# Unsplit float32 weights in six projection blocks, and another order of the head loop, in an encoder trunk

### Which function is being tuned?

```python
def mixer_ab(xn, w_in, w_out, t5_table, ...):
    proj = xn @ w_in                              # 2048 x 4096
    q, k, v, u = jnp.split(proj, [A_WIDTH, 2 * A_WIDTH, 3 * A_WIDTH], axis=-1)
    o_a = dilated_attention(heads(q), heads(k), heads(v), t5_table)       # 8 heads of 128
    y = s5_direction(ug, ..., False) + s5_direction(ug, ..., True) + d_skip * ug
    y = jax.nn.gelu(y.reshape(b, s, B_WIDTH))
    o_b = y * jax.nn.sigmoid(y @ w_glu)           # 1024 x 1024
    return jnp.concatenate([o_a, o_b], axis=-1) @ w_out
```

### What was edited?

Blocks 8 to 13 take no `high` and no `low`. VectorE adds both parts of the input back to one float32 tensor `xf` (which lies where the first two slots of split weights lie), and TensorE multiplies the raw float32 weights with it, one multiplication where there were three; the next load into a slot waits until TensorE has used it. `high` of block 14 waits, in the first two slots, for the end of block 13. The rounds' evictions stand in another place, `store_y` is issued at other pieces of the stream, and VectorE's part of the local kernel moves from blocks 8 and 9 to 10 and 11. In the head loop the operations of ScalarE and VectorE are reordered, one sub of block 14 moves from ahead of the first head's scores into the loop, and subs and gelu are spread over other head steps.

```diff
+J_NAT0, J_NAT1 = 8, 14
...
+def split_subs(n):
+
+
+    return n - min(max(n - 4 * J_NAT0, 0), 4 * (J_NAT1 - J_NAT0))
...
+HEAD_SUBS = [(4 * J_HEADS + 2 * g + 1, 4 * J_HEADS + 2 * g + 2) for g in range(3)] + [(4 * J_HEADS + 7,)]
+HEAD_SUBS += [(4 * J_GLU + 2 * g, 4 * J_GLU + 2 * g + 1) for g in range(4)] + [()]
...
+        xf = at("xf", [P, KT, T], 16 * KB)
...
             def raw_slot(n):
 
                 if n >= 4:
-                    sp.wait_ge(lo_done, n - 3)
+                    if J_NAT0 <= (n - 4) // 4 < J_NAT1:
+                        sp.wait_ge(subs_used, n - 3)
+                    else:
+                        sp.wait_ge(lo_done, split_subs(n - 3))
...
-                    if n == 60 + r:
+                    if n == (56, 57, 58, 60)[r]:
                         store_y(r)
-                    if n == 62 + r:
+                    if n == (58, 59, 61, 62)[r]:
                         load_y(r)
...
             def high(i, j0, jb, s):
                 a.wait_ge(raw_in[s], i * 32 + 16 * (j0 + jb + 1))
-                if not (isinstance(i, int) and j0 + 2 * i + jb == 0):
+                if j0 + jb == J_NAT1 and s < 2:
+                    a.wait_ge(subs_used, 4 * J_NAT1)
+                elif not (isinstance(i, int) and j0 + 2 * i + jb == 0):
                     a.wait_ge(subs_used, i * 8 + (4 * (j0 + jb) + s - 3))
...
-                if j == J_HEADS - 1:
-                    take_round(s)
-
-            for j in range(J_HEADS):
+
+            for j in range(J_HEADS - 1):
+                native = J_NAT0 <= j + 1 < J_NAT1
                 for s in range(3):
-                    high(0, j + 1, 0, s)
+                    if not native:
+                        high(0, j + 1, 0, s)
                     after(j, s)
                 take_tiles(j)
-                high(0, j + 1, 0, 3)
+                if not native:
+                    high(0, j + 1, 0, 3)
                 after(j, 3)
+            for r in range(3):
+                take_round(r)
+            take_tiles(J_HEADS - 1)
+            for s in range(4):
+                high(0, J_HEADS, 0, s)
+            take_round(3)
 
...
+            gelu_tanhs(0)
+
+            for g in range(9):
+                subs = HEAD_SUBS[g]
+                for k, n in enumerate(subs):
+                    if k == 1:
+                        continue
+                    high(0, n // 4 + 1, 0, n % 4)
+                    if n in (4 * J_HEADS + 3, 4 * J_HEADS + 7):
+                        take_tiles(n // 4)
                 if g < HA:
                     probs_high(g, g % 2, pt_a)
-                if g < 4:
-                    for t in (2 * g, 2 * g + 1):
-                        a.wait_ge(gelu_in, t + 1)
-                        nc.scalar.activation(inner[:, t], inner[:, t], ACT.Tanh, scale=GELU_A * GELU_B).then_inc(gelu_tanh, 1)
                 if g + 1 < HA:
                     exps(g + 1, (g + 1) % 2, ss_a, True)
-                if 1 <= g <= HA:
+                if g >= 1:
                     out_high(g - 1, (g - 1) % 2, o_s[:, g - 1, 0, :])
+                if len(subs) > 1 and subs[1] + 4 < 4 * J_OUT0 + 3:
+                    high(0, subs[1] // 4 + 1, 0, subs[1] % 4)
+                if g + 1 < HA:
+                    scale_probs(g + 1)
+                if g < 3:
+                    gelu_tanhs(2 * g + 2)
                 if g == 3:
                     for t in range(NT):
                         a.wait_ge(gelu_out, t + 1)
                         nc.scalar.activation(act[:, NT + t, 0, :], u[:, t], ACT.Copy, scale=0.5).then_inc(y_hi, 1)
-                if g + 1 < HA:
-                    scale_probs(g + 1)
+                m = 2 * (g - 4)
+                if 4 <= g < 8:
+                    take_halves(0, J_GLU + m // 4, 0, glu_group=m // 2 % 2)
                 if g + 2 < HA:
                     head_high(g + 2)
                     a.wait_ge(sc_sum, g + 1)
                     load_bias_a(g + 2)
...
-                if j in (8, 9) and s == 3:
-                    kernel_diagonal(j - 8)
-                if j == J_HEADS - 1:
-                    round_sum(s)
-
-            for j in range(J_HEADS):
-                for s in range(3):
-                    low(0, j + 1, 0, s)
+                if (j, s) == (10, 2):
+                    kernel_diagonal(0)
+                if (j, s) == (11, 2):
+                    kernel_diagonal(1)
+
+            def whole_input():
+
+
+                v.wait_ge(subs_used, 4 * (J_NAT0 - 1) + 2)
+                for m in range(4):
+                    tiles = slice(SUBK * m, SUBK * (m + 1))
+                    tt(xf[:, tiles], act[:, tiles, 0].bitcast(F32), act[:, tiles, 1].bitcast(F32), ALU.add).then_inc(xf_done, 1)
+
+            for j in range(J_HEADS - 1):
+                native = J_NAT0 <= j + 1 < J_NAT1
+                for s in range(4):
+                    if j + 1 == J_NAT0 and s == 2:
+                        whole_input()
+                    if not native:
+                        low(0, j + 1, 0, s)
                     after(j, s)
-                low(0, j + 1, 0, 3)
-                after(j, 3)
+            for r in range(3):
+                round_sum(r)
+            for s in range(4):
+                low(0, J_HEADS, 0, s)
+            round_sum(3)
...
+            head_low(0)
+            head_low(1)
+            low(0, J_HEADS + 1, 0, 0)
+            scores(0, 0, ss_a, bias_a, False)
+            inverse_sums(0, 0)
+            gelu_inner(0)
+            gelu_inner(1)
+            for g in range(9):
+                subs = HEAD_SUBS[g]
+                m = 2 * (g - 4)
+                if subs:
+                    low(0, subs[0] // 4 + 1, 0, subs[0] % 4)
+                if g + 1 < HA:
+                    scores(g + 1, (g + 1) % 2, ss_a, bias_a, False)
                 if g < HA:
                     probs_low(g, g % 2, pt_a)
+                if g + 1 < HA:
+                    inverse_sums(g + 1, (g + 1) % 2)
+                if g >= 1:
+                    out_low(g - 1, (g - 1) % 2, o_s[:, g - 1, 1, :], o_s[:, g - 1, 0, :])
+                if len(subs) > 1 and subs[1] + 4 < 4 * J_OUT0 + 3:
+                    low(0, subs[1] // 4 + 1, 0, subs[1] % 4)
                 if g < 4:
                     gelu_end(2 * g)
                     gelu_end(2 * g + 1)
-                if 1 <= g <= HA:
-                    out_low(g - 1, (g - 1) % 2, o_s[:, g - 1, 1, :], o_s[:, g - 1, 0, :])
-                if g + 1 < HA:
-                    inverse_sums(g + 1, (g + 1) % 2)
-                if g + 2 < HA:
-                    head_low(g + 2)
+                if g < 3:
+                    gelu_inner(2 * g + 2)
+                    gelu_inner(2 * g + 3)
                 if g == 3:
                     for t in range(NT):
                         gelu_low(t)
...
-                pe.wait_ge(lo_done, i * 8 + (4 * (j0 + jb) + s + 1))
+                native = isinstance(i, int) and J_NAT0 <= j0 + jb < J_NAT1
+                if native:
+                    pe.wait_ge(raw_in[s], 16 * (j0 + jb + 1))
+                    if j0 + jb == J_NAT0:
+                        pe.wait_ge(xf_done, s + 1)
+                else:
+                    pe.wait_ge(lo_done, i * 8 + split_subs(4 * (j0 + jb) + s + 1))
                 for k in range(SUBK):
                     kt = SUBK * s + k
+                    if native:
+                        for n in range(2):
+                            cols = slice(n * P, (n + 1) * P)
+                            w, m = (xf[:, kt, cols], raw[:, s, k, :]) if token_major else (raw[:, s, k, cols], xf[:, kt])
+                            last = pe.matmul(psum[:, banks + n, 0:T], w, m, start=(kt == 0), stop=(kt == KT - 1),
+                                             skip_group_check=True)
+                        continue
...
-            v_sub(1)
             pe.wait_ge(y2_done, NROUND)
             scores_a(0)
             for g in range(HA):
-                if g < 3:
-                    v_sub(2 * g + 2)
-                    v_sub(2 * g + 3)
-                if g >= 4:
-                    glu_sub(2 * (g - 4))
-                    glu_sub(2 * (g - 4) + 1)
+                for n in HEAD_SUBS[g]:
+                    if n < 4 * J_GLU:
+                        v_sub(n - 4 * J_HEADS)
+                    else:
+                        glu_sub(n - 4 * J_GLU)
```

More of the change, by code:

```diff
@@ L217, in build @@
         lo_done = sem("lo_done")
+        xf_done = sem("xf_done")
         subs_used = sem("subs_used")
@@ L433, in _ @@
                                     load_bias_c(i * 4 + (p // 12 * 2 + b), b)
-                            sp.wait_ge(lo_done, i * 24 + (4 * j0 + p - 3))
+                            sp.wait_ge(lo_done, i * 24 + split_subs(4 * j0 + p - 3))
                             src = wk[:, SUBK * s:SUBK * (s + 1),
@@ L445, in _ @@
                     for p in range(8):
-                        sp.wait_ge(lo_done, i * 8 + (4 * j0 + p - 3))
```

(28 more changed lines are left out.)

### Where does the old version spend its time?

The page is one execution under the profiler, slowest core; times in us unless marked ns, Lnnn a source line. Parts: engine busy times, 40 slices in busy tenths (PEclk is TensorE's granted clock), DMA queues, the critical chain, the costliest instruction groups (busy, mean ns, idle before and its releaser), DMA issues.

```text
span 2305.9 us, 41100 instructions
## 1 busy us (share of the span) xinstructions
PE 2217.4 (96%) x14291; PEld 1966.6 (85%) x14291; DVE 1580.0 (69%) x2569; ACT 1050.7 (46%) x1497; POOL 168.5 (7%) x154
## 2 busy tenths in 40 slices
PE   6997769999999999999999999999999999999997
PEld 6997668888888888888888888888888888888886
DVE  7799566677567567566677777767756756755765
ACT  7642156544444444444445444545444444444442
POOL 1000000310000000000330000042000000000022
PEclk9999789999999999999999999999999999999999
DMA  8544653667557667666665656555566555666553
GB/s 229 173 126 138 109 164 119 192 191 204 186 183 205 201 187 198 196 185 196 203 201 169 190 170 197 178 182 183 183 199 189 189 187 182 192 197 187 189 187 113
DMA packets 438954, 418.03 MB, mean 181 GB/s; under 512 B 49627, under 2 KB 434859, under 8 KB 438348
## 3 DMA queue, kind: packets, MB, share of 16 engines
q1 hardware_dynamic: 435952, 414.30, 59.3%
q10 hardware_dynamic: 2908, 2.51, 0.4%
HBM read 406.35 MB, written 10.39 MB: 181 GB/s over the span
## 4 chain that ended last, share of the span: by engine, by line
PE 88%; DVE 9%; ACT 1%; issue 1%; DMA 0%; SPq 0%; ACTq 0%; DVEq 0%
PE psum L1522 54%; PE psum L1523 27%; PE psum L1519 3%; DVE ysum L900 3%; DVE whl L900 2%; PE psum L1698 1%; DVE wv L900 1%; DVE fa L900 1%; PE psum L1680 1%; PE psum L1675 0%; ACT whl L536 0%; DMA xin<-in_x 0%; PE psum L1615 0%; PE psum L1718 0%; PE psum L1749 0%
## 5 line engine op out<-in xcount | busy, mean ns | idle before, releaser
L900 DVE TENSOR_TENSOR whl<-raw,whl 128x1024 fp32r<-128x1024 f32 x744 | 916.5, 1242 | 500.6 <-ACT whl L536 498.8
L536 ACT ACTIVATE whl<-raw 128x1024 fp32r<-128x1024 f32 x744 | 788.7, 1061 | 834.3 <-PE psum L1523 686.2
L1522 PE MATMUL psum<-act,whl 128*128 128x512 f32 x2560 | 892.5, 394 | 0.0
L1523 PE MATMUL psum<-act,whl 128*128 128x256 f32 x2560 | 713.6, 279 | 0.0
L1522 PE MATMUL psum<-hid,whl 128*128 128x512 f32 x2048 | 710.3, 392 | 0.0
L1522 PEld LDWEIGHTS psum<-act,whl 128*128 128x128 f32 x2560 | 479.7, 187 | 109.3
L1523 PE MATMUL psum<-hid,whl 128*128 128x256 f32 x2048 | 570.4, 279 | 0.0
L1523 PEld LDWEIGHTS psum<-act,whl 128*128 128x128 f32 x2560 | 482.4, 188 | 0.1
L1522 PEld LDWEIGHTS psum<-hid,whl 128*128 128x128 f32 x2048 | 383.5, 187 | 86.6
L1523 PEld LDWEIGHTS psum<-hid,whl 128*128 128x128 f32 x2048 | 385.8, 188 | 0.0
L547 ACT ACTIVATE half<-psum 128x256 f32<-128x256 f32 x344 | 113.4, 382 | 286.5 <-PE psum L1523 285.8
(11 more groups left out here) (198 smaller groups left out, 1686.6 us busy)
## 6 DMA issues: line engine op xcount, KB each, us to landing
raw<-in_mlp_w SPq DMA_DIRECT2D x512, 512.0 KB, 3.8
raw<-in_c_w_qkv SPq DMA_DIRECT2D x96, 512.0 KB, 4.6
raw<-in_ab_w_in SPq DMA_DIRECT2D x64, 512.0 KB, 4.0
raw<-in_ab_w_out SPq DMA_DIRECT2D x32, 512.0 KB, 4.3
raw<-in_c_w_out SPq DMA_DIRECT2D x32, 512.0 KB, 4.1
raw<-in_s_w_glu SPq DMA_DIRECT2D x8, 512.0 KB, 3.8
bias_c<-rpb_pad SPq DMA_DIRECT2D x64, 64.0 KB, 2.5
rpb_pad<-rpbw SPq DMA_DIRECT2D x4, 889.0 KB, 10.7
```

The costliest lines, as they stand in the source:

```text
L536: nc.scalar.activation(whl[:, s, :, 0, :], raw[:, s], ACT.Copy).then_inc(hi_done, 1)
L900: return nc.vector.tensor_tensor(dst, s0, s1, op)
L1522: pe.matmul(bank, *big, start=first, stop=False, skip_group_check=True)
L1523: last = pe.matmul(bank[:, 0:T], *little, start=False, stop=final, skip_group_check=True)
```

### What were the times without the change?

| | |
|---|---|
| time, median of 3 (lowest to highest) | 2307.63 us (2307.34 to 2308.51) |
| profiled execution: time, span | 2307.66 us, 2305.9 us |
| mean granted TensorE clock | 0.986 |
| busy: TensorE, VectorE, ScalarE | 2217.4, 1580.0, 1050.7 us |
| of it from 140 to 240 us: TensorE, VectorE, ScalarE | 80.90, 96.85, 27.25 us |
| 240 to 260 us: the same | 6.15, 14.40, 2.11 us |
| 300 to 380 us: the same | 56.63, 53.51, 48.28 us |

### Did it help?

Change in run time: -0.61%.

| | before | after |
|---|---|---|
| time, median of 5 (lowest to highest) | 2307.63 us (2306.97 to 2309.17) | 2293.73 us (2292.49 to 2297.46) |
| profiled execution: time, span | 2307.66, 2305.9 us | 2293.73, 2291.9 us |
| busy 140 to 240 us: TensorE, VectorE, ScalarE | 80.90, 96.85, 27.25 us | 89.55, 91.16, 5.70 us |
| first output round starts | 253.8 us | 244.4 us |
| first and last softmax maximum of the eight heads | 296.89, 372.42 us | 288.06, 360.10 us |

The kernel is 13.9 us faster: ratio 0.9939, 95% interval 0.9927 to 0.9950. 12.2 of the 14.0 us between the two spans are there when the output projection starts.

What follows compares the result with a forecast made beforehand. The prediction took VectorE, busy 96.85 of the 100 us from 140 to 240, as setting the pace, not TensorE. It summed 2307.6 - 16 (ahead of the heads) - 3 (head loop) = 2288.6 us, predicting 2289, range 2275 to 2301.

Steps and rivals of the forecast that it cites:

- the first term of the sum: Ahead of the heads: output rounds start at 238, 16 us won out of the possible 24.
- the second: Head loop, 300 to 380 us: a chain of waits with no engine full; 3 us of gain allowed for the new order.
- The scan could then end 24 us earlier, near 229.5.: VectorE's scan: 24 `low`s, 29.2 us, leave the chain, about 4.9 us return for `xf`; end 24 us earlier.
- A sub is 16 of them, 3.5 us: TensorE, plain float32 blocks: 16 multiplications about 0.22 us apart make a sub of 3.5 us; a split sub takes 3.3 us.
- hang behind TensorE's use of block 12 and could start near 222, so I expect the rounds at 238: Before the output rounds: `mloc` loads, issued from 227.3 before, could start near 222; rounds at 238, 16 us won.
- The rounds with block 13, now slightly dearer, are a wash.: Output rounds together with block 13, now slightly dearer: no net gain or loss expected.
- moves the softmax scaling ahead of other work. I allow 3 us of gain.: Head loop, 300 to 380 us: the new order puts softmax scaling ahead of other work, gaining 3 us.
- The way to a slower end,: `mloc` and DRAM round trips stay put, nothing won before heads; new order costs 1 us in eight steps: 2315 us; slower 0.06.

### Why was the prediction right in its direction and range, and which step failed?

**The main cause.** The kernel is 13.9 us faster for two reasons of like size. VectorE, which was full, lost 24 splits of weights beside the scan, so the first of the four S5 output rounds starts at 244.4 us instead of 253.8; and the new order of the head loop shortens it. With the order alone the kernel is 7.6 us faster (ratio 0.9969). With the plain float32 blocks alone it is only 3.0 us faster (0.9988), since the first head's scores then wait for a piece of weights whose load was queued behind the stores of the fourth round; with that store moved behind two loads, the blocks alone give 7.8 us (0.9965). So the order does a second thing: it moves one sub out of the way of the first head, and lets what the blocks win arrive (with the store where the change has it, the first softmax maximum is at 288.1 us with the new order and at 296.3 with the old).

That 13.9 us came so near to the forecast 19 is in part luck: the first term of the sum, 16 us ahead of the heads, was 6.5 too large (9.5 came), and the second, 3 us in the head loop, 4.6 too small (7.6 with the order alone).

**"The scan could then end 24 us earlier, near 229.5."** Right mechanism, too large: it ended 18.3 us earlier, at 235.5, with this operation of after:

```profile
235.11 0.38 DVE L926 TENSOR_TENSOR wv<-ysum 128x128 f32<-128x128 f32 x1
```

In the chain of waits of before a split held the scan up for 1.05 us (two of them 1.14), not for its duration of 1.216; the rest ran beside the next operation. All 24 lay between the first and the last scan step, 25.4 us, less 4.6 for the additions: 20.8. From its first to its last step the scan is 19.9 us shorter; it began 1.6 us later in this execution (142.2 for 140.6).

**"A sub is 16 of them, 3.5 us"** of TensorE for a plain float32 piece of weights. Right: 3.65 us, where a split one takes 3.06 (the chains of waits of after and of before; the second also shows one of the splits that held the scan up):

```profile
159.82 3.65 PE psum L1544 x16
```
```profile
204.16 1.05 DVE whl L900
...
271.28 3.06 PE psum L1519 x24
```

The Trainium skill, page "FP8 and Floating Point Precision", section "TensorE Precision Notes", says that true float32 takes four passes through the array. An estimate by that rule, with one pass for each split multiplication, is 32 passes of 256 columns for a sub against the split one's 24, 1.33 times as long; the trace has 3.65 / 3.06 = 1.19.

**TensorE begins the plain blocks at about 145 us, and the loads of `mloc`, the operand that the rounds wait for, "hang behind TensorE's use of block 12 and could start near 222, so I expect the rounds at 238".** This is the step that failed. I had seen that the loads now hang on TensorE's progress, but not that TensorE itself is held up at the first plain block: VectorE made `xf` only behind its seventh scan step, TensorE waited 7.6 us and began at 153.0, the loads went out from 230.7, and the round started at 244.4. With `xf` made ahead of the scan TensorE began at 145.0, the loads at 223.2, the round at 237.4, 16.4 us earlier than before, and the kernel took 2287.87 us, 21 us less than before, where the prediction had 19. So of the 16 us expected here 9.5 came, and this wait is the difference.

**"The rounds with block 13, now slightly dearer, are a wash."** Right by the sum: from the first round to the first maximum 43.0 us before, 43.7 after. What I had not priced is that both kernels run the first round at half clock, behind a standstill of TensorE (14.2 us before, 7.25 after). A stretch of that round before, with the granted clock third from the end:

```profile
256.00:262.00 6.00, 6.00 (x122) 4.71 (x120) 0.00 (x0) 0.00 (x0) 0.00 (x0) 0.50 0.28 88
```

With `mloc` fetched earlier there was no standstill, the granted clock stayed at 1.00, the first round took 5.2 us instead of 8.45, and the kernel took 2283.19 us, 10 us less than the change. The Trainium skill, page "TensorE: Matmul & The Clock Gate", Part 1, says that an idle engine falls to 1.2 GHz, half of 2.4; the granted 0.50 agrees.

**The new order of the head loop: it "moves the softmax scaling ahead of other work. I allow 3 us of gain."** Under-sized: the order alone gave 7.6 us, interval 4 to 10. The time from one head's softmax maximum to the next shows where: with the order alone the first four of these steps got slower by 3.5 us together (40.2 for 36.7 us), the fifth, with gelu's splits, took 13.6 instead of 19.6, each later one 8.7 instead of 9.6. In the fifth TensorE waited 2.50 us for VectorE's splits of gelu, where before it waited 8.22; that is nearly the whole gain of this step. By this wait the gain comes from gelu, whose inner term and tanh the order issues a step earlier, rather than from the softmax scaling that the prediction named; no run moved either alone, so this is read from the traces and not shown. In the second step, 11.8 us for 9.7, VectorE waited 1.3 us for a bias load; what else makes the first steps slower stays open.

**The way to a slower end,** that the trips through DRAM stay where they were and the order costs time, did not happen, but half of it was close: with the plain blocks alone the piece of weights queued behind the fourth round's stores took all but 0.6 us of the 9.1 won before the first head.

1.8 us of the 14.0 between the spans arise behind the head loop, where no instruction differs. From the start of the output projection to the end the profiles of the eight kernels timed here lie between 1922.5 and 1926.3 us, so this difference is not put down to the change.

### What carries over to other kernels?

When the engine that sets the pace is relieved, look next at what was issued in the order of its progress: here loads that hung on VectorE's splits hung on TensorE afterwards, and one late operand (four additions placed seven scan steps too late) moved them all. Small stores in a queue that also carries weights stand ahead of weights that are due; what they cost depends on who needs the next piece first. Moving such a store is no sure gain: behind two loads it gave 4.8 us with the old head order and nothing with the new, where a bias load landed late in its place. Two parts of a change timed singly need not add up: one may hold back the other's gain.

### What did the runs show of the hardware?

A plain float32 multiplication of 128 x 128 by 256 columns shows as two instructions, 3.65 / 16 = 0.228 us apart. After standstills of 7.25 and 14.2 us TensorE's granted clock was 0.50, and a round that takes 5.2 us at full clock took 8.45. Eight small stores kept the queue for 4.5 us, and a due load of weights was issued behind them.
